# Sums of squares for two RMS norms: eight matmul calls per norm against adds on VectorE and one call

## The chip, the cores and the metric

The kernel runs on all 8 cores of one Trainium2 chip as one launch, with no communication between cores. The time is device microseconds of the slowest core. Each core's TensorE has a granted clock, listed with every run; 1.00 is the higher of its two levels.

## What is computed

The reference is one layer of a streaming encoder: a mixer with retention heads and sparse attention heads, then a squared-ReLU MLP. What matters here is the end of the layer, with its three RMS norms over the model's 1024 features (D), after the mixer's heads have been put together:

```python
def rms_norm(x, gain):
    xf = x.astype(jnp.float32)
    y = xf * lax.rsqrt(jnp.mean(xf * xf, axis=-1, keepdims=True) + EPS)
    return (y * gain.astype(jnp.float32)).astype(x.dtype)
...
    mix = jnp.concatenate([o_ret.astype(x.dtype), o_att.astype(x.dtype)], axis=-1) @ w_out
    h = x + rms_norm(mix, g_post_mix)
    f = rms_norm(h, g_pre_ffn) @ w_up
    f = jnp.square(jax.nn.relu(f)) @ w_down
    y = h + rms_norm(f, g_post_ffn)
```

Everything is float32. Each core has 144 tokens of its own (MINE): 128 of the prompt and the 16 new ones of one running stream.

## The kernel before, in words

The program is written by hand for each engine. Every engine has its own list of instructions, in the order of the source, and they meet at semaphores (`wait_ge`, `then_inc`). The late part works with features on the 128 partitions and tokens along the free dimension, so a vector of 1024 features is 8 chunks (DC) of 128x144.

Its stages on TensorE, in order, are Out (8 blocks, one for each chunk of `mix @ w_out`), Up (32 blocks of `w_up`) and Down (8 chunks of four blocks, `w_down`). A block is one 128x1024 piece of raw float32 weights, landed by a DMA on SP's queue in a ring of 22 places; its 8 matmuls stand in `own_full` (line 1346). The profile shows each float32 matmul as two records with a weight load each, so a block is 16 records.

For the norms, ScalarE squares each finished chunk out of PSUM (line 736 for Out, 756 for Down) into `sq_m` or `sq_y`. VectorE multiplies the same chunk by the norm's gain and keeps it in SBUF (line 1245 into `t_m`, 1295 into `y`). In Out ScalarE also makes `x_up` (739) and, from the scaled chunk, `t_up` (741), with which Up's first block begins before the norm is known. The sum over the partitions is done on TensorE by `summed` (lines 1725 to 1731): the chunk's squares are loaded as weights, a column of ones is the moving operand, and the result is one column in PSUM bank 3. There are two matmuls per call, since 144 tokens need two sets of at most 128 (the second set overlaps the first). Before the change `summed` is called for every chunk, eight times for the first norm and eight times for the last, and adds up in bank 3; the call for chunk i-1 stands behind the block (or the four blocks) of chunk i. The middle norm has one call already (`sq_h`, summed over the chunks by one VectorE reduction, line 1272).

Behind the sum, VectorE makes the mean of squares (`mean_square`, line 1250), GpSimd takes the power -1/2 (777), TensorE spreads the scale to all partitions (`spread_scale`, 1737), and VectorE keeps it (1254) and applies it (1263 and 1265 for h; 1302 and 1304 for y, after which SP sends y out). In Out, five chunks of Up's first block stand on TensorE between the sum and the spreading.

Out uses three PSUM banks in turn: block i, from the fourth on, waits until chunk i-3 has been squared (`m_sq`) and scaled (`m_scaled`). The first halves of its blocks 0 to 2 are done earlier, so these three are half blocks. Down has eight chunks in seven banks; only the last waits for a bank (`d_scaled`). `m_scaled` and `d_scaled` count VectorE's finished instructions, so each wait on them names a position in VectorE's list.

Of the kernel before, what the change touches and what calls it, by code (L numbers as in the profile page):

```python
# [17 lines left out]
P = 128  # L18
D = 1024
DC = D // P  # L20
# [172 lines left out]
def layer_kernel(nc, a, o):  # L193
# [21 lines left out]
    y, sq_y = place_in(region, "y", [P, DC, MINE]), place_in(region, "sq_y", [P, DC, MINE])  # L215
# [16 lines left out]
    ident, pair_ones, ones = place("ident", [P, P]), place("pair_ones", [P, P]), place("ones", [P, P])  # L232
# [40 lines left out]
    sq_m, t_m = place_in(region, "sq_mix", [P, DC, MINE]), place_in(region, "t_mix", [P, DC, MINE])  # L273
    x_up, t_up = place_in(region, "x_for_up", [P, DC, MINE]), place_in(region, "t_for_up", [P, DC, MINE])
    sq_h = t_m[:, 0]
# [39 lines left out]
    with ExitStack() as ctx:  # L315
        sems = {}

        def sem(name):
            if name not in sems:
                sems[name] = ctx.enter_context(nc.semaphore(name))  # L320
            return sems[name]

        wide = [ctx.enter_context(nc.psum_tensor(f"wide{i}", [P, 1024], F32)) for i in range(4)]
        bank = [x[:, 512 * i:512 * (i + 1)] for x in wide for i in range(2)]
# [34 lines left out]
        def raw(b):  # L359
# [45 lines left out]
        m_done, m_sq, m_scaled, h_done = (sem(f"out_{n}") for n in ("proj", "sq", "scaled", "h"))  # L405
        h_sq, h_sum, h_gained = (sem(f"h_{n}") for n in ("sq", "sum", "gained"))

        n_ssq, n_ms, n_scale, n_spread, n_kept = (
            sem(f"late_norms_{n}") for n in ("ssq", "ms", "scale", "spread", "kept"))
        u_done, u_root, f_done = (sem(f"up_{n}") for n in ("proj", "root", "squared"))  # L410
        d_done, d_sq, d_scaled, y_done, y_out = (
            sem(f"dn_{n}") for n in ("proj", "sq", "scaled", "y", "out"))
# [119 lines left out]
        def _(act):  # L532
# [48 lines left out]
            for t in range(TILES):  # L581
                n = rows_of(t)
# [151 lines left out]
            for i in range(DC):  # L734
                act.wait_ge(m_done, i + 1)
                nc.scalar.activation(sq_m[:, i], out_bank(i)[:, 0:MINE], ACT.Square).then_inc(m_sq, 1)
                if i == 0:
                    act.wait_ge(st_out, 32)
                nc.scalar.activation(x_up[:, i], xo[:, i], ACT.Copy, scale=gains[:, 2, i:i + 1]).then_inc(h_gained, 1)
                act.wait_ge(m_scaled, i + 1)  # L740
                nc.scalar.activation(t_up[:, i], t_m[:, i], ACT.Copy, scale=gains[:, 2, i:i + 1]).then_inc(h_gained, 1)
            for c in range(DC):
                act.wait_ge(h_done, c + 1)
# [88 lines left out]
        def _(dve):  # L832
# [409 lines left out]
            dve.wait_ge(st_out, 32)  # L1242
            for i in range(DC):
                dve.wait_ge(m_sq, i + 1)
                nc.vector.tensor_scalar(t_m[:, i], out_bank(i)[:, 0:MINE], gains[:, 1, i:i + 1], None,
                                        ALU.mult).then_inc(m_scaled, 1)

# [8 lines left out]

            mean_square(0)
            keep_scale(0)
            dve.wait_ge(m_scaled, DC)
            dve.wait_ge(h_gained, 2 * DC)  # L1260
            for i in range(0, DC, 2):
                c = slice(i, i + 2)
                nc.vector.tensor_tensor(t_m[:, c], t_m[:, c], repeated(r_post[:], 1, 2), ALU.mult).then_inc(m_scaled, 1)
                dve.wait_ge(m_scaled, DC + i // 2 + 1)
                nc.vector.tensor_tensor(h[:, c], t_m[:, c], xo[:, c], ALU.add).then_inc(h_done, 2)
            u0 = f_root[:, 0, 0]
            dve.wait_ge(u_done, 1)
            nc.vector.tensor_tensor(u0, up_banks(0)[:, 0, 0:MINE], r_post[:], ALU.mult).then_inc(m_scaled, 1)
            dve.wait_ge(m_scaled, DC + 5)
            nc.vector.tensor_tensor(u0, bank[2][:, 0:MINE], u0, ALU.add).then_inc(m_scaled, 1)  # L1270
            dve.wait_ge(h_sq, 2)
            nc.vector.reduce_sum(sq_h, sq_m[:].rearrange("p c n -> p n c"), axis=AXIS_X).then_inc(h_sum, 1)
# [3 lines left out]
            def root(i):  # L1276
                dve.wait_ge(u_done, UP_GROUPS[i][-1] + 1)
                if i == 0:
                    keep_scale(1)
                if i == 0:  # L1280
                    dve.wait_ge(m_scaled, DC + 6)
                    nc.vector.scalar_tensor_tensor(u0, u0, 0.0, r_pre[:], ALU.max, ALU.mult)
                    nc.vector.scalar_tensor_tensor(f_root[:, 0, 1], up_banks(0)[:, 1, 0:MINE], 0.0, r_pre[:], ALU.max,
                                                   ALU.mult).then_inc(u_root, 1)
                    return
                if i >= 2:
                    dve.wait_ge(f_done, i - 1)
                nc.vector.scalar_tensor_tensor(f_root[:, i % 2], up_banks(i)[:, :, 0:MINE], 0.0, repeated(r_pre[:], 1, 2),  # L1288
                                               ALU.max, ALU.mult).then_inc(u_root, 1)
# [2 lines left out]
                root(i)  # L1292
            for n in range(DC):
                dve.wait_ge(d_sq, n + 1)
                nc.vector.tensor_scalar(y[:, n], down_bank(n)[:, 0:MINE], gains[:, 3, n:n + 1], None,  # L1295
                                        ALU.mult).then_inc(d_scaled, 1)
            mean_square(2)
            keep_scale(2)
            dve.wait_ge(d_scaled, DC)
            for i in range(2):  # L1300
                c = slice(4 * i, 4 * i + 4)
                nc.vector.tensor_tensor(y[:, c], y[:, c], repeated(r_last[:], 1, 4), ALU.mult).then_inc(d_scaled, 1)
                dve.wait_ge(d_scaled, DC + i + 1)
                nc.vector.tensor_tensor(y[:, c], y[:, c], h[:, c], ALU.add).then_inc(y_done, 1)

        @block.tensor
        def _(pe):
# [82 lines left out]
            for k in range(TILES):  # L1390
                if k < SUMMED_BY_PE:
                    pe.wait_ge(x_squared, k + 1)
                    for c in range(DC):
                        mm = nc.tensor.matmul(bank[7][:, 32 + k:33 + k], x_sq[:, k % 2, c], ones[:, 0:1], start=c == 0,  # L1394
                                              stop=c == DC - 1)
                    mm.then_inc(ssq, 1)
                else:
                    pe.wait_ge(x_summed, k + 1 - SUMMED_BY_PE)
                    nc.tensor.matmul(bank[7][0:rows_of(k), 32 + k:33 + k], rs[:, tokens(k)], ones[:, 0:1], start=True,
                                     stop=True).then_inc(ssq, 1)  # L1400
# [16 lines left out]
            for t in range(TILES):  # L1417
                pe.wait_ge(v_raw, 1 if t < 4 else 2 if t < 6 else 3)
                mm = nc.tensor.transpose(av_place(t), vT[:, tokens(t)], ident[:])
# [3 lines left out]
            for t in range(TILES):  # L1423
                n = rows_of(t)
                mm = spread(bank[t // 4][:, P * (t % 4):P * (t % 4) + n], rs_col[0:n, t:t + 1])
# [34 lines left out]
            for j in range(0, 16, 2):  # L1460
# [9 lines left out]
                if j == 4:  # L1470
# [3 lines left out]
                    for r in head_rows:  # L1474
                        mm = nc.tensor.matmul(bank[7][r, P:P + LS], iqS[r], kiS[r], start=True, stop=True)
# [7 lines left out]
            for m in range(PAIRS):  # L1483
                own_columns(bank[aq_bank[m]], AQ + m, x_mine).then_inc(q_done, 1)
                if m == 0:
# [3 lines left out]
                                     stop=True).then_inc(s_summed, 1)  # L1489
# [184 lines left out]
            for k, (k0, n) in enumerate(parts):  # L1674
                mm = nc.tensor.transpose(bank[6][0:n, P * k:P * (k + 1)], ps_s[:, k0:k0 + n], ident[:])
# [18 lines left out]
            for m in range(1, PAIRS):  # L1694
# [7 lines left out]
                if m == PAIRS - 1:  # L1702
# [3 lines left out]
                    for p in range(PAIRS):  # L1706
                        out, c0 = spread_place(p // 2), MINE * (p % 2)
                        spread_pair(out[:, c0:c0 + P], scales_wide[0][:, P * p:P * (p + 1)])
                        mm = spread_pair(out[:, c0 + P:c0 + MINE], scales_wide[1][:, P * p:P * (p + 1)])
# [12 lines left out]
                own_full(out_bank(i)[:, 0:MINE], OUT + i, mix, chunks=range(PAIRS))  # L1722


            def summed(squares, n, chunks=DC):

                for k, (first, _) in enumerate(token_sets):
                    mm = nc.tensor.matmul(bank[3][:, k:k + 1], squares[:, first:first + P], ones[:, 0:1], start=n == 0 and k == 0,  # L1728
                                          stop=n == chunks - 1, skip_group_check=True)
                if n == chunks - 1:  # L1730
                    mm.then_inc(n_ssq, 1)

            def spread_scale(i):
                pe.wait_ge(n_scale, i + 1)
# [7 lines left out]
            for i in range(DC):  # L1742
                if i >= 3:
                    pe.wait_ge(m_sq, i - 2)
                    pe.wait_ge(m_scaled, i - 2)
                own_full(out_bank(i)[:, 0:MINE], OUT + i, mix, chunks=range(PAIRS if i < 3 else 0, DC)).then_inc(m_done, 1)
                if i >= 1:
                    pe.wait_ge(m_sq, i)
                    summed(sq_m[:, i - 1], i - 1)
            pe.wait_ge(m_sq, DC)  # L1750
            summed(sq_m[:, DC - 1], DC - 1)
            pe.wait_ge(m_scaled, 6)
            x_ready, t_ready = (lambda c, k=k: pe.wait_ge(h_gained, 2 * c + k) for k in (1, 2))
            own_full(bank[2][:, 0:MINE], UP, x_up, ready=x_ready, chunks=range(5))
            spread_scale(0)
# [2 lines left out]
            for i, units in enumerate(UP_GROUPS):  # L1758
                if i >= 3:
                    pe.wait_ge(u_root, i - 2)  # L1760
                for j, n in enumerate(units):
                    if n == 0:
                        continue
                    own_full(up_banks(i)[:, j, 0:MINE], UP + n, hg,
                             ready=lambda c: pe.wait_ge(h_gained, 2 * DC + c + 1)).then_inc(u_done, 1)
                    if n == 2:
                        pe.wait_ge(h_sum, 1)
                        summed(sq_h, 0, 1)
                    if n == 3:
                        spread_scale(1)  # L1770
            pe.wait_ge(n_kept, 2)
            group_of = [next(i for i, units in enumerate(UP_GROUPS) if n in units) for n in range(FF)]
            for n in range(DC):
                if n == DC - 1:
                    pe.wait_ge(d_scaled, 1)
                for q in range(4):
                    if n == 0:
                        pe.wait_ge(f_done, group_of[DC * (q + 1) - 1] + 1)
                    own_full(down_bank(n)[:, 0:MINE], DOWN + 4 * n + q, f[:, DC * q:DC * (q + 1)], q == 0,
                             q == 3).then_inc(d_done, 1)  # L1780
                if n >= 1:
                    pe.wait_ge(d_sq, n)
                    summed(sq_y[:, n - 1], n - 1)
            pe.wait_ge(d_sq, DC)
            summed(sq_y[:, DC - 1], DC - 1)
            spread_scale(2)


# [72 lines left out]
```

## Time and profile before

| | |
|---|---|
| runs | 437.38, 434.58 and 436.15 us, median 436.15 |
| profiled execution | 437.63 us |
| its span on the slowest core (core 6) | 435.8 us |
| spans of all cores | 428.0 to 435.8 us |
| granted clock, mean over each core | 0.977 (core 6) to 0.994 (core 0) |

The profile is of one execution, on its slowest core. The span runs from the core's first instruction to its last; the execution's own time is longer by what lies around it. In the rows below PE is TensorE's matmuls, PEld its weight loads, DVE is VectorE, ACT is ScalarE and POOL is GpSimd; L1728 is line 1728. A row of the timeline merges neighbours of one kind (x16), and its busy time is a union of overlapping records, so a start-to-start distance tells more of TensorE's pace than a busy time. The brackets at the end of such a row give the idle time of the engine ahead of it and what ended it.

### The profile page before, as it was taken

How to read it: one execution, taken by the hardware profiler on the slowest of the kernel's cores; microseconds unless marked ns; L12 is line 12 of the kernel's file. 1: busy time of each engine (PE TensorE's matmuls, PEld its weight loads, DVE VectorE, ACT ScalarE, POOL GpSimd, SP SyncE). 2: the span in 40 equal slices, each digit the busy share in tenths (PEclk: the TensorE clock that was granted, in tenths of full speed). 3: DMA queues.
4: the chain of work that ended last, by engine and by line, in shares of the span. 5: the costliest groups of instructions: out<-in, count | busy, mean ns of one | idle time of the engine just before them, and what ended most of it. 6: DMA issues, size and time to landing. Idle time of an engine off the chain costs nothing.

```text
span 435.8 us, 7535 instructions; the slowest of 8 cores (428.0 to 435.8 us)
## 1 busy us (share of the span) xinstructions
PE 410.5 (94%) x2912; PEld 358.6 (82%) x2912; DVE 208.8 (48%) x586; ACT 165.5 (38%) x291; POOL 64.6 (15%) x66
## 2 busy tenths in 40 slices
PE   2899969999999999999999988999999999999993
PEld 2688958689888875577776777998999999999993
DVE  0684655789998977787663573115111110000003
ACT  3674353646765656545622463343101110000000
POOL 3493400000111221212123320000000000000000
PEclk9999997999999999999999799999999999999997
DMA  6682585121632110910002992398788877820001
GB/s 187 221 207 67 194 238 193 49 98 43 224 117 79 50 48 5 190 14 2 0 3 71 321 352 104 124 301 311 214 269 271 260 270 261 281 97 2 0 2 54
DMA packets 23451, 63.10 MB, mean 145 GB/s; under 512 B 4712, under 2 KB 8696, under 8 KB 23416
## 3 DMA queue, kind: packets, MB, share of 16 engines
q1 hardware_dynamic: 21088, 60.44, 43.9%
q10 hardware_dynamic: 2328, 2.19, 1.6%
q8 instruction: 23, 0.38, 0.4%
q14 instruction: 12, 0.10, 0.1%
HBM read 61.38 MB, written 1.24 MB: 144 GB/s over the span
## 4 chain that ended last, share of the span: by engine, by line
PE 60%; issue 30%; DMA 4%; DVE 3%; ACT 2%; ACTq 1%; POOLq 0%; POOL 0%; DVEq 0%
PE wide L1310 11%; PE wide L1311 10%; PE wide L1312 10%; PE wide L1333 6%; PE wide L1346 4%; PE wide L1394 2%; DMA w_iw_raw<-in_w_iw 2%; PE wide L1647 2%; PE wide L1332 2%; PE wide L1654 2%; DMA w_raw_early<-in_w_blocks 2%; PE wide L1456 2%; PE wide L1522 2%; PE wide L1539 1%; PE wide L1728 1%
## 5 line engine op out<-in xcount | busy, mean ns | idle before, releaser
L1310 PE MATMUL wide<-w_hi_lo,x_hi_lo 128*128 128x512 f32 (+1 forms) x144 | 57.9, 402 | 0.0
L1311 PE MATMUL wide<-w_hi_lo,x_hi_lo 128*128 128x512 f32 (+1 forms) x144 | 56.9, 395 | 0.0
L1312 PE MATMUL wide<-w_hi_lo,x_hi_lo 128*128 128x512 f32 (+1 forms) x144 | 56.7, 394 | 0.0
L622 ACT ACTIVATE junk<-score,key 128x1024 bf16<-128x1024 f32 x32 | 36.7, 1147 | 19.5 <-DVE key L901 19.3
L1346 PE MATMUL wide<-h_gained,w_raw_x 128*128 128x144 f32 x272 | 34.8, 288 | 0.1
L1333 PE MATMUL wide<-x_hi_lo,w_hi_lo 128*128 128x288 f32 x112 | 31.2, 358 | 3.5 <-issue 3.5
L1346 PEld LDWEIGHTS wide<-h_gained,w_raw_x 128*128 128x128 f32 x272 | 33.8, 190 | 0.6 <-ACT h_gained L744 0.5
L1295 DVE TENSOR_SCALAR y<-wide,gains 128x144 f32<-128x144 f32 x8 | 2.9, 368 | 62.7 <-ACT sq_y L756 62.7
L459 DVE TENSOR_TENSOR w_hi_lo<-w_raw_early,w_hi_lo 128x1024 fp32r<-128x1024 f32 x24 | 29.0, 1214 | 7.9 <-ACT w_hi_lo L455 7.8
L1312 PEld LDWEIGHTS wide<-w_hi_lo,x_hi_lo 128*128 128x128 f32 (+1 forms) x144 | 25.5, 177 | 7.9
L1310 PEld LDWEIGHTS wide<-w_hi_lo,x_hi_lo 128*128 128x128 f32 (+1 forms) x144 | 25.5, 177 | 7.9 <-issue 0.4
L790 POOL TENSOR_TENSOR rot_tmp<-rot_a,rot_b 128x256 f32<-128x256 f32 x14 | 10.4, 745 | 143.6 <-DVE rot_b L1078 143.6
L1311 PEld LDWEIGHTS wide<-w_hi_lo,x_hi_lo 128*128 128x128 f32 (+1 forms) x144 | 25.5, 177 | 6.8
L455 ACT ACTIVATE w_hi_lo<-w_raw_early 128x1024 fp32r<-128x1024 f32 x25 | 26.1, 1049 | 12.0 <-DMA w_raw_early<-in_w_blocks 11.8
L1288 DVE SCALAR_TENSOR_TENSOR f_root<-wide,r_pre 128x288 f32<-128x288 f32 x15 | 6.9, 457 | 47.7 <-PE wide L1346 47.7
L1346 PE MATMUL wide<-f,w_raw_mid 128*128 128x144 f32 x224 | 28.3, 287 | 0.0
L777 POOL TENSOR_TENSOR r_columns<-mean_squares,minus_half 128x2 f32<-128x2 f32 x3 | 2.1, 699 | 173.8 <-DVE mean_squares L1250 173.8
L1346 PEld LDWEIGHTS wide<-f,w_raw_mid 128*128 128x128 f32 x224 | 27.7, 190 | 0.0
L753 ACT ACTIVATE f<-f_root 128x288 f32<-128x288 f32 x16 | 7.0, 443 | 54.2 <-DVE f_root L1288 47.9
L756 ACT ACTIVATE sq_y<-wide 128x144 f32<-128x144 f32 x8 | 2.3, 291 | 62.4 <-PE wide L1346 62.4
L1333 PEld LDWEIGHTS wide<-x_hi_lo,w_hi_lo 128*128 128x128 f32 x112 | 22.3, 204 | 3.8 <-issue 3.7
L1310 PE MATMUL wide<-x_hi_lo,w_hi_lo 128*128 128x264 f32 (+1 forms) x72 | 25.2, 350 | 0.0
(283 smaller groups left out, 860.7 us busy)
## 6 DMA issues: line engine op xcount, KB each, us to landing
w_raw_mid<-in_w_blocks SPq DMA_DIRECT2D x30, 512.0 KB, 6.2
w_raw_early<-in_w_blocks SPq DMA_DIRECT2D x27, 512.0 KB, 4.6
w_raw_x<-in_w_blocks SPq DMA_DIRECT2D x27, 512.0 KB, 5.2
w_raw_late<-in_w_blocks SPq DMA_DIRECT2D x15, 512.0 KB, 5.2
x_in<-in_x_p SPq DMA_DIRECT2D x7, 512.0 KB, 5.9
near<-toeplitz_scratch SPq DMA_DIRECT2D x8, 128.0 KB, 4.9
out_y<-y SPq DMA_DIRECT2D x2, 288.0 KB, 2.2
x_own<-in_x_p SPq DMA_DIRECT2D x1, 512.0 KB, 8.7
```

Of the source, the lines that this page charges most:

```text
L455: nc.scalar.activation(part(0, b), raw(b), ACT.Copy).then_inc(w_hi, 1)
L459: kind.tensor_tensor(part(1, b), raw(b), part(0, b).bitcast(F32), ALU.subtract).then_inc(w_lo[by_pool(b)], 1)
L622: nc.scalar.activation(junk[:], score[:], ACT.Sign, scale=-1.0, bias=limit, accum_out=c_sum[:, 1:2]).then_inc(sl_act, 1)
L790: nc.gpsimd.tensor_tensor(dst[0:n], ra[0:n, i % 2], rb[0:n, i % 2], ALU.add).then_inc(r_rot, 1)
L1310: nc.tensor.matmul(out, lhs[0], rhs[0], start=first, stop=False)
L1311: nc.tensor.matmul(out, lhs[0], rhs[1], start=False, stop=False)
L1312: return nc.tensor.matmul(out, lhs[1], rhs[0], start=False, stop=last)
L1332: nc.tensor.matmul(out[:, 0:n], lo, parts[:, 0, c], start=False, stop=False)
L1333: mm = nc.tensor.matmul(out[:, 0:2 * n].rearrange("p (k n) -> p k n", k=2), hi, parts[:, :, c], start=starts, stop=stops)
L1346: mm = nc.tensor.matmul(out, raw(b)[:, P * c:P * (c + 1)], src[:, c], start=first and c == 0, stop=last and c == DC - 1)
L1394: mm = nc.tensor.matmul(bank[7][:, 32 + k:33 + k], x_sq[:, k % 2, c], ones[:, 0:1], start=c == 0, stop=c == DC - 1)
L1456: mm = nc.tensor.matmul(out, qT[a][r, m], kT[b][r, cols], start=k == 0, stop=k == 2)
```

## The change

For both norms, VectorE adds each chunk's squares to the sum of those before, in place, ahead of the scaling of that chunk: seven adds of 128x144. TensorE calls `summed` once, on the last chunk's tile, which then holds the sum of all eight, behind a wait for the last add. The counts of `m_scaled` and `d_scaled` are renumbered: add i is the 2i-th increment, scale i the (2i+1)-th. `summed` for the middle norm does what it did.

```diff
 # ScalarE, Out
-                act.wait_ge(m_scaled, i + 1)
+                act.wait_ge(m_scaled, 2 * i + 1)
                 nc.scalar.activation(t_up[:, i], t_m[:, i], ACT.Copy, scale=gains[:, 2, i:i + 1]).then_inc(h_gained, 1)
...
 # VectorE, Out
             for i in range(DC):
                 dve.wait_ge(m_sq, i + 1)
+                if i:
+                    dve.wait_ge(m_scaled, 2 * i - 2)
+                    nc.vector.tensor_tensor(sq_m[:, i], sq_m[:, i], sq_m[:, i - 1], ALU.add).then_inc(m_scaled, 1)
                 nc.vector.tensor_scalar(t_m[:, i], out_bank(i)[:, 0:MINE], gains[:, 1, i:i + 1], None,
                                         ALU.mult).then_inc(m_scaled, 1)
...
             mean_square(0)
             keep_scale(0)
-            dve.wait_ge(m_scaled, DC)
+            dve.wait_ge(m_scaled, 2 * DC - 1)
...
 # VectorE, Down
             for n in range(DC):
                 dve.wait_ge(d_sq, n + 1)
+                if n:
+                    dve.wait_ge(d_scaled, 2 * n - 2)
+                    nc.vector.tensor_tensor(sq_y[:, n], sq_y[:, n], sq_y[:, n - 1], ALU.add).then_inc(d_scaled, 1)
                 nc.vector.tensor_scalar(y[:, n], down_bank(n)[:, 0:MINE], gains[:, 3, n:n + 1], None,
                                         ALU.mult).then_inc(d_scaled, 1)
...
 # TensorE
-            def summed(squares, n, chunks=DC):
+            def summed(squares):
 
                 for k, (first, _) in enumerate(token_sets):
-                    mm = nc.tensor.matmul(bank[3][:, k:k + 1], squares[:, first:first + P], ones[:, 0:1], start=n == 0 and k == 0,
-                                          stop=n == chunks - 1, skip_group_check=True)
-                if n == chunks - 1:
-                    mm.then_inc(n_ssq, 1)
+                    mm = nc.tensor.matmul(bank[3][:, k:k + 1], squares[:, first:first + P], ones[:, 0:1], start=True, stop=True)
+                mm.then_inc(n_ssq, 1)
...
             for i in range(DC):
                 if i >= 3:
                     pe.wait_ge(m_sq, i - 2)
-                    pe.wait_ge(m_scaled, i - 2)
+                    pe.wait_ge(m_scaled, 2 * (i - 3) + 1)
                 own_full(out_bank(i)[:, 0:MINE], OUT + i, mix, chunks=range(PAIRS if i < 3 else 0, DC)).then_inc(m_done, 1)
-                if i >= 1:
-                    pe.wait_ge(m_sq, i)
-                    summed(sq_m[:, i - 1], i - 1)
-            pe.wait_ge(m_sq, DC)
-            summed(sq_m[:, DC - 1], DC - 1)
-            pe.wait_ge(m_scaled, 6)
+            pe.wait_ge(m_scaled, 2 * DC - 2)
+            summed(sq_m[:, DC - 1])
...
-                        summed(sq_h, 0, 1)
+                        summed(sq_h)
...
-                if n >= 1:
-                    pe.wait_ge(d_sq, n)
-                    summed(sq_y[:, n - 1], n - 1)
-            pe.wait_ge(d_sq, DC)
-            summed(sq_y[:, DC - 1], DC - 1)
+            pe.wait_ge(d_scaled, 2 * DC - 2)
+            summed(sq_y[:, DC - 1])
             spread_scale(2)
```

## Rows read from the trace of the kernel before

**Rows 1.** The page's first part: busy time, share of the span, instructions.

```profile
PE 410.5 (94%) x2912; PEld 358.6 (82%) x2912; DVE 208.8 (48%) x586; ACT 165.5 (38%) x291; POOL 64.6 (15%) x66
```

**Rows 2.** Busy time by stretch, core 6: us, PE, PEld, DVE, ACT, POOL, clock, DMA.

```profile
306.00:362.00 56.00, 56.00 (x460) 56.00 (x459) 7.21 (x18) 6.56 (x15) 0.00 (x0) 1.00 0.80 258
362.00:430.00 68.00, 66.86 (x548) 66.59 (x546) 3.53 (x11) 2.77 (x9) 0.69 (x1) 1.00 0.28 92
```

**Rows 3.** Timeline of the end of Out: start us, us, engine, line, operation.

```profile
288.29 2.02 PEld L1346 LDWEIGHTS wide<-mix,w_raw_mid 128*128 128x128 f32 x16
...
290.25 0.54 PEld L1728 LDWEIGHTS wide<-ones,sq_mix 128*128 128x128 f32 x4
...
290.70 2.02 PEld L1346 LDWEIGHTS wide<-mix,w_raw_mid 128*128 128x128 f32 x16
...
292.65 1.18 PEld L1728 LDWEIGHTS wide<-ones,sq_mix 128*128 128x128 f32 x8
...
292.97 0.29 ACT L736 ACTIVATE sq_mix<-wide 128x144 f32<-128x144 f32 x1 [1.26 <-PE wide L1346]
...
293.30 0.37 DVE L1245 TENSOR_SCALAR t_mix<-wide,gains 128x144 f32<-128x144 f32 x1 [2.04 <-ACT sq_mix L736]
...
293.76 1.28 PEld L1346 LDWEIGHTS wide<-x_for_up,w_raw_x 128*128 128x128 f32 x10
```

**Rows 4.** Timeline of Down and the end.

```profile
369.45 7.91 PEld L1346 LDWEIGHTS wide<-f,w_raw_mid 128*128 128x128 f32 x64
...
377.29 0.54 PEld L1728 LDWEIGHTS wide<-ones,sq_y 128*128 128x128 f32 x4
...
377.75 7.90 PEld L1346 LDWEIGHTS wide<-f,w_raw_mid 128*128 128x128 f32 x64
...
385.58 0.54 PEld L1728 LDWEIGHTS wide<-ones,sq_y 128*128 128x128 f32 x4
...
427.01 1.18 PEld L1728 LDWEIGHTS wide<-ones,sq_y 128*128 128x128 f32 x8
...
427.33 0.29 ACT L756 ACTIVATE sq_y<-wide 128x144 f32<-128x144 f32 x1 [8.00 <-PE wide L1346]
427.66 0.37 DVE L1295 TENSOR_SCALAR y<-wide,gains 128x144 f32<-128x144 f32 x1 [7.92 <-ACT sq_y L756]
428.32 0.16 DVE L1250 TENSOR_SCALAR mean_squares<-wide 128x2 f32<-128x2 f32 x1 [0.29 <-PE wide L1728]
```

**Rows 5.** The chain that ended last, in order of time, end of Out.

```profile
292.94 0.34 PE wide L1728 x4
...
293.32 0.60 PE wide L1728 x4
```

**Rows 6.** Groups by shape, 275 to 436 us: count, busy us, mean ns, idle before.

```profile
L1728 PEld LDWEIGHTS wide<-ones,sq_mix 128*128 128x128 f32 x32 | 4.3, 191 | 0.1
...
L741 ACT ACTIVATE t_for_up<-t_mix,gains 128x144 f32<-128x144 f32 x8 | 3.3, 415 | 1.1 <-DVE t_mix L1245 0.2
...
L1263 DVE TENSOR_TENSOR t_mix<-t_mix,r_post 128x288 f32<-128x288 f32 x4 | 1.8, 454 | 0.0
...
L1270 DVE TENSOR_TENSOR f_root<-wide,f_root 128x144 f32<-128x144 f32 x1 | 0.3, 308 | 0.0
```

**Rows 7.** Busy time by stretch in Down, columns as in rows 2.

```profile
386.00:390.00 4.00, 4.00 (x34) 4.00 (x35) 0.37 (x1) 0.19 (x1) 0.00 (x0) 1.00 0.02 5
```

**Rows 8.** Timeline of TensorE: the starts after those two waits.

```profile
65.99 0.58 PE L1333 MATMUL wide<-x_hi_lo,w_hi_lo 128*128 128x288 f32 x1 [3.52 <-issue]
...
303.90 0.61 PE L1728 MATMUL wide<-ones,t_mix 128*128 128x1 f32 x4 [0.81 <-DVE t_mix L1272]
```

**Rows 9.** Busy time by stretch, around two waits of TensorE, columns as in rows 2.

```profile
64.00:68.00 4.00, 2.01 (x9) 2.04 (x10) 3.93 (x10) 1.26 (x2) 0.00 (x0) 0.57 1.03 305
68.00:72.00 4.00, 4.00 (x22) 4.00 (x22) 2.45 (x6) 1.46 (x3) 0.00 (x0) 0.57 0.44 166
303.00:304.00 1.00, 0.19 (x2) 0.10 (x1) 0.84 (x1) 0.00 (x0) 0.00 (x0) 1.00 0.69 279
```

More of the change, by code:

```diff
@@ L1263, in _ @@
                 nc.vector.tensor_tensor(t_m[:, c], t_m[:, c], repeated(r_post[:], 1, 2), ALU.mult).then_inc(m_scaled, 1)
-                dve.wait_ge(m_scaled, DC + i // 2 + 1)
+                dve.wait_ge(m_scaled, 2 * DC + i // 2)
                 nc.vector.tensor_tensor(h[:, c], t_m[:, c], xo[:, c], ALU.add).then_inc(h_done, 2)
@@ L1268, in _ @@
             nc.vector.tensor_tensor(u0, up_banks(0)[:, 0, 0:MINE], r_post[:], ALU.mult).then_inc(m_scaled, 1)
-            dve.wait_ge(m_scaled, DC + 5)
+            dve.wait_ge(m_scaled, 2 * DC + 4)
             nc.vector.tensor_tensor(u0, bank[2][:, 0:MINE], u0, ALU.add).then_inc(m_scaled, 1)
@@ L1280, in root @@
                 if i == 0:
-                    dve.wait_ge(m_scaled, DC + 6)
+                    dve.wait_ge(m_scaled, 2 * DC + 5)
                     nc.vector.scalar_tensor_tensor(u0, u0, 0.0, r_pre[:], ALU.max, ALU.mult)
@@ L1298, in _ @@
             keep_scale(2)
-            dve.wait_ge(d_scaled, DC)
+            dve.wait_ge(d_scaled, 2 * DC - 1)
             for i in range(2):
@@ L1302, in _ @@
                 nc.vector.tensor_tensor(y[:, c], y[:, c], repeated(r_last[:], 1, 4), ALU.mult).then_inc(d_scaled, 1)
-                dve.wait_ge(d_scaled, DC + i + 1)
+                dve.wait_ge(d_scaled, 2 * DC + i)
                 nc.vector.tensor_tensor(y[:, c], y[:, c], h[:, c], ALU.add).then_inc(y_done, 1)
```

## The prediction

> **What bounds the kernel now.** I read the page's first part, then busy time by stretch, then the timeline of the two stages that the change touches. TensorE is busy for 94% of the span and VectorE for 48% [rows 1]. That is a mean over the whole program, so the question is what holds in the stages touched. In the late ones TensorE has no gap: from 306 to 362 us it is busy for all 56.00 us, and from 362 to 430 us for 66.86 of 68.00, while VectorE and ScalarE have under 8 us of work in each [rows 2]. Out (to about 293 us) and Down (362 to 428 us) are a row of weight loads at a fixed pace with the squares' sums between them. In the timeline look at start times, since busy times of loads and matmuls overlap. In Out a block of 16 records starts at 288.29, the sum behind it at 290.25, the next block at 290.70, so 1.96 us are the block and 0.45 the sum [rows 3]. In Down a chunk without a sum ahead of it starts at 369.45 and the sum behind it at 377.29, so 7.84 us for 64 records. With a sum ahead the period is 385.58 - 377.29 = 8.29 us, so the sum again costs 0.45 [rows 4]. Nothing else is on that path: ScalarE squares chunk n-1 while TensorE multiplies chunk n, so the sums don't wait for their squares.
>
> The end of each stage is different. Here TensorE has nothing left but sums. The last block's loads end at 292.65, eight records of L1728 follow (two calls), and the next matmul's load is at 293.76 [rows 3]. The chain splits these: the call for chunk 6 takes 0.34 us from 292.94 and the call for chunk 7 starts at 293.32 [rows 5], 0.06 us behind the end of the last square (292.97 + 0.29 = 293.26) [rows 3]. So chunk 6's call lies inside the wait for chunk 7's square and costs nothing now. Down ends in the same way at 427.01, with the square at 427.33 [rows 4].
>
> **What goes.** Each norm has eight calls, four records each, 32 loads [rows 6]. Seven calls per norm go. Six of them (chunks 0 to 5) stand between blocks and cost 0.45 us; the seventh (chunk 6) was covered. That is 2 x 6 x 0.45 = 5.4 us. The price of a call is taken from periods, so the semaphore waits that go with it are in it.
>
> First I show the row: a record with one moving column costs 0.45 / 4 = 0.11 us, a record with 144 columns 7.84 / 64 = 0.12 us [rows 4]. So the short ones are nearly as dear as the long ones. The Trainium skill's page "TensorE: Matmul & The Clock Gate" (in Part 1, "Wait — 56ns, not 53.3ns?") says that matmuls can start some 25 ns apart however few columns they have. By that a call would cost an estimated 0.10 us and the twelve 1.2 us. The same page's section "LDWEIGHTS (loading the stationary operand)" lets a load's time go with its 128 columns, an estimated 0.43 us for four. The row stands with the second rule, and I keep 0.45.
>
> **What is added, in the stream.** Seven adds per norm on VectorE, 128x144 float32, both inputs in SBUF. The nearest row is L1270, the same size with one input in PSUM: 308 ns; above it lies L1263, twice the size and all in SBUF: 454 ns [rows 6]. The add can't be below nothing, since it is an instruction more. I take 0.31. For chunks 1 to 6 it lies beside matmuls, but only if the ring of three banks in Out holds. An add stands ahead of the scale of its chunk on VectorE; behind the scale wait ScalarE's t_for_up and TensorE's block three chunks on. Per chunk this is square 0.29, add 0.31, scale 0.37 [rows 3], t_for_up 0.42 [rows 6] and some 0.1 between engines: 1.5 us. The new period is 1.96, so each chunk leaves 0.47 us. The three half blocks at the start of Out come every 0.98 us (half of 1.96) and let ScalarE fall behind by up to 0.5 us each; the ring gives TensorE two chunks of leave, and block 3 onward pays this back. If the cover went, the period could be no longer than the loop of 1.5 us, which is under 1.96 anyway. The added waits of VectorE on its own semaphore name instructions two back, which are done by then. In Down the period is 7.84 us and the cover is not in question. No DMA is moved, and nothing on SP's or POOL's queue.
>
> **What is added, at the two ends.** Chunk 7's add comes between its square and the only sum, with TensorE idle and nothing to cover it. VectorE starts 0.04 us behind the square (293.26 to 293.30) [rows 3], adds for 0.31, and TensorE starts 0.06 later, as it does now behind ScalarE. So the sum comes 0.35 us later relative to the last block, in each norm: 0.7 us. From both sides: 0.30 (the add at 0.26) to 0.50 (the add as long as the 454 ns form) each. What is queued behind TensorE's new wait is the first block of Up after Out (it could have run, so TensorE does idle), and after Down only the scale's spreading. The scale of chunk 7 (0.37 us) now runs behind the add. It ends before the sum of some 0.60 us [rows 5] does, so the mean of squares isn't delayed again. From the sum on, the power on POOL, the spreading and the stage behind keep their distances: TensorE still has the same five chunks of x_for_up to cover POOL with.
>
> **The sum.** -5.4 + 0.7 = -4.7 us. The profiled execution took 437.63 us (span 435.8), so it would take 432.9. It was 1.5 us above the median of the runs shown, 436.15; off the median the time is 431.5 us, 1.1% less. All cores run the same late stages, so the slowest should gain as much as the others.
>
> **Rivals.**
> - *Only one half arrives* (436.15 - 2.35 = 433.8). A faster Out could meet weights that have not landed, or the bank ring could take back what Out gains. For it: the loop on ScalarE and VectorE fills 1.5 of 1.96 us. Against it: the weights run far ahead, for in Down the DMA has gone quiet by 386 us (share 0.02) while TensorE multiplies until 427 [rows 4, 7], and in Up the DMA share is 0.80 [rows 2].
> - *The removed calls were cheaper.* The chain puts 0.34 us to a call in the stream [rows 5]. The other 0.11 would then belong to the change of block and stay: 12 x 0.34 - 0.7 = 3.4 us, 432.8 off the median. Against it: the 7.84 us from 369.45 to 377.29 hold changes of block and of chunk without a call [rows 4]. By the 25 ns of the Trainium skill's page "TensorE: Matmul & The Clock Gate" (section as above) it would go further, to an estimated 12 x 0.10 - 0.7 = 0.5 us, 435.7; the same period speaks against that.
> - *The clock falls at the end of Out*, the case on the other side. There TensorE would idle or work on short records for some 1.3 us instead of 1.0 (292.94 to 293.32 + 0.60) [rows 5], just ahead of Up. After a wait of 3.52 us [rows 8] the granted clock did fall, 2.4 to 1.2 GHz, to a mean of 0.57 in both stretches from 64 to 72 us, so for about 8 x 0.43 / 0.5 = 6.9 us [rows 9]. A microsecond at the lower level loses at most 0.5. Were it low from the end of Out through the waits to 306 us, 13 us, this would cost up to 6.5 us and the time would be 431.5 + 6.5 = 438.0; it decides from 4.7 / 0.5 = 9.4 us at the lower level. Against it: after the wait of 0.81 us at 303 us [rows 8], with 0.19 of a microsecond busy, the clock stayed at 1.00 [rows 9], and that wait with its short records (0.81 + 0.61) is as long as the new one. The denser stream alone is no reason: Up has no short records from 306 on and keeps 1.00 [rows 2].
>
> **How the numbers follow.** The forecast has 0.82, one half 0.11, cheaper calls 0.03, the clock 0.04. About 1% is what a measurement of this kernel can tell from no change (the three runs lie from 434.58 to 437.38). The forecast's 1.07% lies just beyond that line, 0.3 us on the faster side, so of its 0.82 I give 0.52 to faster by over 1% and 0.29 to within 1%, and 0.01 to luck the other way. One half (0.5%) and the cheaper calls go to within 1%, and of the clock 0.02 to each of within and slower. So faster 0.52, same 0.45, slower 0.03. For the range, the terms give 431.2 (0.46 a call and ends of 0.30 each: -5.5 + 0.6) to 431.9 (0.44 and 0.50: -5.3 + 1.0). Below goes the scatter of the runs (434.58 lies 1.6 under their median), and above, the range reaches 1 us past the half gain of 433.8: 429.5 to 434.8.
>
> **What would show it.** L1728 (its successor) with four records per norm in place of 32 (the middle norm has four already); in Out blocks starting every 1.96 us and in Down every 7.84, without L1728 between; 14 adds of about 0.31 us on VectorE; at both ends the sum's first matmul some 0.41 us behind the last square in place of 0.06; granted clock 1.00 through 293 to 428 us; the stretch from the first block of Out to the last instruction shorter by 4.7 us. I am wrong if the periods stay above 2.0 or 7.9 us, if an add takes over 0.5 us, if TensorE waits for m_scaled before the blocks of Out, or if the clock falls at 293 us.

## The result, and the profile after

The kernel after takes 0.9905 of the time before (95% interval 0.9876 to 0.9933): medians of 432.75 us after and 437.28 before, 14 runs each. That is 4.5 us between the medians; the forecast was 4.7 us and a time of 431.5. Three of the 28 runs were far slower than the rest (494.82 and 454.63 us before, 451.2 after) and are left out of the ratio, and in the profiled execution of e6 below cores 4 and 5 ran at a lower clock throughout Up and Down, so e6 is read on the other six.

The page of the profile after, first the span, then busy time:

```profile
span 430.6 us, 7451 instructions; the slowest of 8 cores (423.5 to 430.6 us)
...
PE 406.3 (94%) x2856; PEld 354.6 (82%) x2856; DVE 211.5 (49%) x600; ACT 165.4 (38%) x291; POOL 64.5 (15%) x66
```

TensorE has 56 records less (14 calls of four), VectorE 14 instructions more, and TensorE's share of the span is what it was [rows 1]. The slowest core's span fell by 5.2 us, more than the change gave, because this core reached Out 0.6 us earlier than the slowest core of the execution before. So I measure the change on a piece that begins at the same instruction in every kernel: the *late stretch*, from the start of the first square of Out (L736) to the start of the last add into y. Before, this is 278.53 to 432.56, 154.03 us; on the eight cores of that execution it lies between 154.01 and 154.03. After, it is 277.96 to 427.30, 149.34 us, on core 0, and 149.34 to 149.35 on five cores of eight. The gain is 4.69 us.

The timeline of the end of Out in the kernel after (columns as in rows 3):

```profile
287.76 0.29 ACT L736 ACTIVATE sq_mix<-wide 128x144 f32<-128x144 f32 x1 [0.60 <-PE wide L1352]
...
288.08 0.31 DVE L1247 TENSOR_TENSOR sq_mix<-sq_mix 128x144 f32<-128x144 f32 x1 [1.37 <-ACT sq_mix L736]
...
289.72 0.29 ACT L736 ACTIVATE sq_mix<-wide 128x144 f32<-128x144 f32 x1 [0.60 <-PE wide L1352]
...
290.04 0.31 DVE L1247 TENSOR_TENSOR sq_mix<-sq_mix 128x144 f32<-128x144 f32 x1 [1.37 <-ACT sq_mix L736]
290.26 0.36 DVE L1248 TENSOR_SCALAR t_mix<-wide,gains 128x144 f32<-128x144 f32 x1
290.40 0.52 PEld L1734 LDWEIGHTS wide<-ones,sq_mix 128*128 128x128 f32 x4 [0.94 <-DVE sq_mix L1247]
290.40 0.61 PE L1734 MATMUL wide<-ones,sq_mix 128*128 128x1 f32 x4 [0.72 <-DVE sq_mix L1247]
...
290.84 1.28 PEld L1352 LDWEIGHTS wide<-x_for_up,w_raw_x 128*128 128x128 f32 x10
...
291.04 0.16 DVE L1253 TENSOR_SCALAR mean_squares<-wide 128x2 f32<-128x2 f32 x1 [0.42 <-PE wide L1734]
```

Two squares stand 289.72 - 287.76 = 1.96 us apart, in place of 2.40 (a block and a call) [rows 3]. Behind the last square the order is new: square to 290.01, add from 290.04, the sum's first load and matmul at 290.40, so 0.39 us behind the square in place of 0.06 [rows 3, 5]. The brackets of L1734 name the add as what TensorE waited for; its matmuls stood idle for 0.72 us.

The same in Down (columns as in rows 4):

```profile
366.53 15.75 PEld L1352 LDWEIGHTS wide<-f,w_raw_mid 128*128 128x128 f32 x128
...
374.69 0.29 ACT L756 ACTIVATE sq_y<-wide 128x144 f32<-128x144 f32 x1 [7.55 <-PE wide L1352]
375.02 0.31 DVE L1300 TENSOR_TENSOR sq_y<-sq_y 128x144 f32<-128x144 f32 x1 [7.47 <-ACT sq_y L756]
...
382.53 0.29 ACT L756 ACTIVATE sq_y<-wide 128x144 f32<-128x144 f32 x1 [7.55 <-PE wide L1352]
...
421.73 0.29 ACT L756 ACTIVATE sq_y<-wide 128x144 f32<-128x144 f32 x1 [7.55 <-PE wide L1352]
422.06 0.31 DVE L1300 TENSOR_TENSOR sq_y<-sq_y 128x144 f32<-128x144 f32 x1 [7.25 <-ACT sq_y L756]
...
422.42 0.52 PEld L1734 LDWEIGHTS wide<-ones,sq_y 128*128 128x128 f32 x4 [0.94 <-DVE sq_y L1300]
...
423.06 0.16 DVE L1253 TENSOR_SCALAR mean_squares<-wide 128x2 f32<-128x2 f32 x1 [0.42 <-PE wide L1734]
...
424.05 0.62 PE L1741 MATMUL wide<-ident,r_columns 128*128 128x128 f32 x4 [1.02 <-POOL r_columns L777]
```

128 records now run as one row, and the period is 382.53 - 374.69 = 7.84 us. From the start of the last square to the mean of squares it takes 423.06 - 421.73 = 1.33 us; it was 428.32 - 427.33 = 0.99 [rows 4]. Busy time and clock at the end of Out and in Up and Down (columns as in rows 2):

```profile
290.00:293.00 3.00, 2.60 (x22) 2.60 (x23) 1.02 (x4) 0.72 (x3) 0.71 (x1) 1.00 1.03 422
293.00:302.00 9.00, 8.08 (x61) 7.42 (x60) 6.22 (x13) 4.03 (x10) 0.14 (x1) 1.00 0.91 333
302.00:358.00 56.00, 56.00 (x460) 56.00 (x459) 7.15 (x17) 6.56 (x15) 0.55 (x1) 1.00 0.80 256
358.00:422.00 64.00, 63.70 (x520) 63.48 (x519) 4.35 (x14) 2.74 (x9) 0.00 (x0) 1.00 0.31 104
```

### The profile page after: what moved, and what is told of

Read it like the earlier page. It is cut to its first block, busy times and chain, and to the rows that moved or that the text cites. A ratio compares the mean times of both kernels' runs of the same rounds, so it can differ in the third digit from the quotient of the medians.

```text
span 430.6 us, 7451 instructions; the slowest of 8 cores (423.5 to 430.6 us)
## 1 busy us (share of the span) xinstructions
PE 406.3 (94%) x2856; PEld 354.6 (82%) x2856; DVE 211.5 (49%) x600; ACT 165.4 (38%) x291; POOL 64.5 (15%) x66
## 3 DMA queue, kind: packets, MB, share of 16 engines
HBM read 61.38 MB, written 1.24 MB: 145 GB/s over the span
## 4 chain that ended last, share of the span: by engine, by line
PE 61%; issue 29%; DMA 4%; DVE 3%; ACT 2%; ACTq 1%; POOLq 0%; POOL 0%; DVEq 0%
PE wide L1316 11%; PE wide L1317 10%; PE wide L1318 10%; PE wide L1339 6%; PE wide L1352 4%; PE wide L1400 2%; PE wide L1653 2%; PE wide L1660 2%; PE wide L1338 2%; DMA w_iw_raw<-in_w_iw 2%; DMA w_raw_early<-in_w_blocks 2%; PE wide L1462 2%; PE wide L1528 2%; PE wide L1545 1%; ACTq L536 1%
## 5 line engine op out<-in xcount | busy, mean ns | idle before, releaser
L1300 DVE TENSOR_TENSOR sq_y<-sq_y 128x144 f32<-128x144 f32 x7 | 2.2, 309 | 51.0 <-ACT sq_y L756 51.0
```

## The experiments

Each was read by the late stretch on all eight cores, and by the distance of squares. e4, e7 and e8 ran once and e6 twice, so for these four there is no ratio of whole times.

**One norm at a time.** e1 is the kernel after with Down as it was, e2 the kernel before with Down changed. The edit of e2 (that of e1 is its mirror):

```diff
+                if n:
+                    dve.wait_ge(d_scaled, 2 * n - 2)
+                    nc.vector.tensor_tensor(sq_y[:, n], sq_y[:, n], sq_y[:, n - 1], ALU.add).then_inc(d_scaled, 1)
...
-                if n >= 1:
-                    pe.wait_ge(d_sq, n)
-                    summed(sq_y[:, n - 1], n - 1)
-            pe.wait_ge(d_sq, DC)
-            summed(sq_y[:, DC - 1], DC - 1)
+            pe.wait_ge(d_scaled, 2 * DC - 2)
+            summed(sq_y[:, DC - 1], 0, 1)
```

> Only the first norm (Out) is changed; the last norm keeps its eight calls. The late stretch is taken from the start of the first square of Out to the start of the last add into y: 154.0 us in the kernel before (278.53 to 432.56), 149.3 in the kernel after (277.96 to 427.30). Theory (six calls per norm at 0.45 us against one add of 0.35 at the end, and the rest of the stage just moves up): half of the gain, 2.35 us, so a late stretch of 151.7 us, blocks of Out every 1.96 us and chunks of Down every 8.29. Rival (Out gives its gain back in waits on weights or at the middle norm): a late stretch of 154.0, with new idle time of TensorE in Up. Ratio to the kernel before by the theory 0.9946, by the rival 1.000.

> Only the last norm (Down) is changed; Out keeps its eight calls. Theory: the other half, 2.35 us, a late stretch of 151.7 us, chunks of Down every 7.84 us and blocks of Out every 2.41. Rival (Down is held by something else than TensorE once the calls are gone): periods of Down between 7.84 and 8.29 and a late stretch of 152.5 to 154.0 us. Ratio by the theory 0.9946.

Measured: late stretches of 151.68 to 151.69 us for e1 and 151.67 to 151.69 for e2. The halves are 2.35 us each and add up to the whole. Squares of Out stand 1.96 us apart in e1 and 2.41 in e2; those of Down 8.29 and 7.84. In the whole time a half is at the edge of what can be told from no change: 0.9973 (0.9939 to 1.0007) and 0.996 (0.9933 to 0.9986). Both rivals fall: nothing that Out gains is given back in Up, and with the calls gone Down runs at the pace of TensorE's records.

**The calls twice.** The kernel before with ten calls more:

```diff
                     summed(sq_m[:, i - 1], i - 1)
+                    if 2 <= i < DC - 1:
+                        summed(sq_m[:, i - 1], i - 1)
...
                     summed(sq_y[:, n - 1], n - 1)
+                    if 2 <= n < DC - 1:
+                        summed(sq_y[:, n - 1], n - 1)
```

> The kernel before, with the calls for chunks 1 to 5 made twice in each norm, ten calls more; so the squares of these chunks count twice in the sums. Theory (a call costs 0.45 us wherever it stands in the stream): 4.5 us more, a late stretch of 158.5 us, blocks of Out every 2.86 and chunks of Down every 8.74 us, ratio 1.010. Rival (the 0.45 us hold a part that belongs to the change of block and not to the call, with 0.34 for the call itself): 3.4 us more, a late stretch of 157.4, periods of 2.75 and 8.63 us. By the 25 ns between starts of the Trainium skill's page "TensorE: Matmul & The Clock Gate" (Part 1) the ten would cost an estimated 1.0 us.

Measured: 158.48 to 158.50 us, 4.46 more for ten calls, so 0.446 each; ratio 1.013 (1.0056 to 1.0204). The timeline of Down:

```profile
386.96 0.98 PEld L1728 LDWEIGHTS wide<-ones,sq_y 128*128 128x128 f32 x8
...
387.87 4.22 PEld L1346 LDWEIGHTS wide<-f,w_raw_x 128*128 128x128 f32 x34
```

Eight records take 0.91 us from load to next load. No change of block was added here, so the whole 0.45 us belong to the call, and the chain's 0.34 us for a call [rows 5] is a division of overlapping records, not a price.

**What a call's 0.45 us are.** Three kernels change what a call loads, for chunks 1 to 5 of each norm. e7 leaves out the second set of tokens (two records per call), e4 loads 32 columns in place of 128, e8 makes e4's call twice, as e3 does with the whole one:

```diff
 # e7
-                for k, (first, _) in enumerate(token_sets):
+                for k, (first, _) in enumerate(token_sets[:1] if 1 <= n <= DC - 3 else token_sets):
 # e4, e8
-                    mm = nc.tensor.matmul(bank[3][:, k:k + 1], squares[:, first:first + P], ones[:, 0:1], start=n == 0 and k == 0,
+                    some = 32 if 1 <= n <= DC - 3 else P
+                    mm = nc.tensor.matmul(bank[3][0:some, k:k + 1], squares[:, first:first + some], ones[:, 0:1], start=n == 0 and k == 0,
```

> The kernel before, with one matmul (128 tokens) in place of two in the calls for chunks 1 to 5 of each norm, so two records per call in place of four; the squares of the 16 tokens of the second set are left out there. Theory (each record of a 128-column load costs 0.11 us, and the call has no other price): a call of 0.22 to 0.23 us, blocks of Out every 2.18, chunks of Down every 8.06 us, late stretch 154.0 - 10 x 0.225 = 151.8 us. Rival (a call costs something by itself, a wait or a switch of operands, whatever its records): periods above 2.25 and 8.12 us.

> The kernel before, with weight loads of 32 columns in place of 128 in the calls for chunks 1 to 5 of each norm; the squares of the other tokens of these chunks are left out of the sums. The number of calls, matmuls and waits stays. Theory A (the load of 128 columns sets the price of a call, and goes with its columns): a call of some 0.11 us in place of 0.45, blocks of Out every 2.07 us, chunks of Down every 7.95, and a late stretch of 154.0 - 10 x 0.34 = 150.6 us. Theory B (each record costs 0.11 us whatever it loads, or the waits of the call are the price): periods of 2.41 and 8.29 us and 154.0 us as before.

> As the run with narrow loads (32 columns in the calls for chunks 1 to 5; the squares of the other tokens of these chunks are left out), but each of these calls is made twice, so that the second one follows loads of its own shape; these 32 tokens' squares count twice. With one narrow call the periods were 2.37 (Out) and 8.25 us (Down), 153.7 us in all. Theory A (a narrow record costs 0.05 us or less, and the rest of the narrow call's price is paid once at the change between 128 and 32 columns): 0.1 to 0.2 us more per call, periods of 2.5 to 2.6 and 8.35 to 8.47, a late stretch of 154.8 to 155.9 us. Theory B (a record costs 0.10 us whatever it loads): 0.41 more, 2.78 and 8.66, a late stretch of 157.8 us.

e7 gave 151.78 to 151.80 us and periods of 2.18 and 8.06: half the records, half the price. e4 gave 153.68 to 153.70 us with periods of 2.37 and 8.25, close to theory B and far from A; read alone, it says that the width of a load hardly matters. The timeline shows that two things cancel (e4 first, then e8):

```profile
374.67 7.90 PEld L1346 LDWEIGHTS wide<-f,w_raw_mid 128*128 128x128 f32 x64
...
382.71 0.20 PEld L1729 LDWEIGHTS wide<-ones,sq_y 128*32 128x32 f32 x4
```

```profile
387.38 0.33 PEld L1729 LDWEIGHTS wide<-ones,sq_y 128*32 128x32 f32 x8
...
387.72 7.89 PEld L1346 LDWEIGHTS wide<-f,w_raw_x 128*128 128x128 f32 x64
```

The block of e4 begins its loads at 374.67 and would be through them at 374.67 + 7.84 = 382.51, but the first narrow load starts at 382.71: 0.20 us are lost ahead of a load of another shape, and in the row of 128 columns there is no such gap. e8 measures the narrow records without this: the second call adds 8.38 - 8.25 = 0.13 us (154.94 to 154.96 us in all), 0.03 per record, where one of 128 columns takes 0.11. So theory A holds for the record (a quarter of the columns, 0.28 of the time), and the first narrow call costs 0.41 - 0.13 = 0.28 us besides. In e3 the second of two like calls cost no less than the first, so this is not the price of a first call; I take it for the change of shape, of the load and of what is written together, which these runs don't part. With one call per chunk narrower loads would have saved little of the sums' price.

**The last add.** e5 is the kernel after without the add of chunk 7; TensorE sums chunks 0 to 6 while it would wait, and chunk 7 by itself:

```diff
-                if i:
+                if 0 < i < DC - 1:
                     dve.wait_ge(m_scaled, 2 * i - 2)
...
-            pe.wait_ge(m_scaled, 2 * DC - 2)
-            summed(sq_m[:, DC - 1])
+            pe.wait_ge(m_scaled, 2 * DC - 4)
+            summed(sq_m[:, DC - 2], 0, 2)
+            pe.wait_ge(m_sq, DC)
+            summed(sq_m[:, DC - 1], 1, 2)
```

> The kernel after, but chunk 7 isn't added: VectorE adds chunks 0 to 6, TensorE sums that tile while ScalarE squares chunk 7, and a second call sums chunk 7's own squares into the same column. Theory (the last add stands uncovered between the last square and the sum, 0.34 us in each norm, and the call for chunks 0 to 6 lies in TensorE's wait for the last square): the mean of squares starts 0.99 us behind the start of the last square as in the kernel before, in place of 1.33, and the late stretch falls from 149.34 to 148.65 us; ratio to the kernel before 0.988 to 0.989. Rival (the second call costs what the add cost, or the middle of the program waits elsewhere for the 0.34 us of Out): 149.0 to 149.4 us.

> The kernel after, unchanged, beside the others on one chip: a late stretch of 149.3 us, ratio to the kernel before 0.989 to 0.991.

Measured: 148.66 to 148.67 us on six cores of eight (148.77 and 148.85 on two), 149.34 to 149.36 for the kernel after on six cores (149.76 and 149.78 on two). The timeline of e5 at the end of Down:

```profile
420.39 1.18 PEld L1734 LDWEIGHTS wide<-ones,sq_y 128*128 128x128 f32 x8
...
420.71 0.29 ACT L756 ACTIVATE sq_y<-wide 128x144 f32<-128x144 f32 x1 [7.55 <-PE wide L1352]
...
421.70 0.16 DVE L1253 TENSOR_SCALAR mean_squares<-wide 128x2 f32<-128x2 f32 x1 [0.29 <-PE wide L1734]
```

The mean of squares stands 0.99 us behind the last square again, and 0.34 us per norm come back, which is the price of the last add. The ratios, 0.9898 (0.9871 to 0.9925) for e5 and 0.9918 (0.9889 to 0.9947) for the kernel after beside it, can't tell 0.7 us apart; the traces can.

**A long wait at the end of Out.** The rival of the clock made stronger, by two reductions on VectorE ahead of the last add:

```diff
                     dve.wait_ge(m_scaled, 2 * i - 2)
+                    if i == DC - 1:
+                        nc.vector.reduce_sum(hg[:, 0], sq_m[:, 0:6].rearrange("p c n -> p n c"), axis=AXIS_X)
+                        nc.vector.reduce_sum(hg[:, 1], sq_m[:, 0:6].rearrange("p c n -> p n c"), axis=AXIS_X)
                     nc.vector.tensor_tensor(sq_m[:, i], sq_m[:, i], sq_m[:, i - 1], ALU.add).then_inc(m_scaled, 1)
```

> The kernel after with two reductions of 128x864 on VectorE (results unused) ahead of the last add of Out, 0.75 x 2.10 = 1.58 us each, so that TensorE's wait at the end of Out grows from 0.7 to some 3.9 us. Theory (the wait costs its own length and the clock holds): a late stretch of 149.3 + 3.2 = 152.5 us, granted clock 1.00. Rival (the clock falls ahead of Up, as it did after a wait of 3.5 us earlier in the program, for some 6.9 us at half): 152.5 + up to 3.4 = 156 us, with less than 1.00 in the stretch that follows.

On cores 0 to 3 the late stretch is 153.49, 153.97, 154.38 and 153.34 us, on cores 6 and 7 153.35 and 152.93. The timeline and the stretches of core 0:

```profile
288.74 0.61 PE L1737 MATMUL wide<-ones,sq_mix 128*128 128x1 f32 x4 [3.75 <-DVE sq_mix L1250]
...
289.18 1.94 PEld L1355 LDWEIGHTS wide<-x_for_up,w_raw_x 128*128 128x128 f32 x10
```

```profile
285.00:289.00 4.00, 0.26 (x3) 0.26 (x3) 3.62 (x4) 0.59 (x3) 0.00 (x0) 1.00 1.00 352
289.00:294.00 5.00, 5.00 (x30) 5.00 (x30) 1.75 (x5) 0.85 (x3) 0.71 (x1) 0.66 0.73 232
294.00:300.00 6.00, 5.61 (x45) 5.29 (x43) 4.38 (x8) 3.59 (x9) 0.00 (x0) 1.00 0.50 162
```

The wait grew from 0.72 to 3.75 us, so the wait alone gives 149.35 + 3.03 = 152.4. The other 0.5 to 2.0 us come with the clock, which on core 0 fell to 0.66 on average in the 5 us after the wait and was back at 1.00 behind them; the ten loads behind the sum took 1.94 us there and 1.28 in the kernel after. My theory, that the clock holds, falls for such a wait, and the rival's mechanism is there, at under two thirds of the price I had put on it (3.4 us).

## Why the prediction was right, and where it was off

- **What bounds the stages.** Right. TensorE's row of records set Out and Down, and with the calls gone both run at the pace read ahead of time (1.96 and 7.84 us). e1 and e2 show this for each stage by itself.
- **What goes: twelve calls of 0.45 us.** Right in number and price. e3 measured 0.446 by adding calls, the trace after by taking them away: the squares of Out and Down are together 14.44 - 11.76 + 57.56 - 54.88 = 5.36 us nearer. That chunk 6's call cost nothing shows in e5, where a call stands in its place again and costs nothing. The rule of the Trainium skill's page "TensorE: Matmul & The Clock Gate" (section "LDWEIGHTS (loading the stationary operand)"), by which a load's time goes with its columns, agrees with e7 and e8: 0.11 us a record at 128 columns, 0.03 at 32. By the 25 ns between starts in Part 1 of the same page the ten calls of e3 would have cost an estimated 1.0 us; they cost 4.46.
- **What is added, in the stream.** Right: 308 ns per add in Out and 309 in Down, TensorE never waited for `m_scaled` ahead of a block, and Out's period is TensorE's own. The loop that I put at 1.5 us was shorter: while ScalarE was behind, at the half blocks, two squares stood 1.24 us apart. I had added the links one behind the other and left x_for_up out. In the trace x_for_up runs beside the add, the scale starts 0.22 us behind the start of an add of 0.31, and the next square starts 0.32 us behind the start of a t_for_up of 0.41.
- **What is added, at the ends: 0.35 us each.** Right: 1.33 - 0.99 = 0.34 in both, and e5 took it back.
- **The clock.** Right at the end of Out (1.00 from 290 to 422 us on core 0, and on the other seven in the same stages), and off at one place that the prediction had not asked about: the end of Down. On three of eight cores the clock fell to its lower level before the last spreading had ended. On core 4 of the kernel after, the same four records that take 0.62 us on core 0 took:

```profile
419.79 1.04 PE L1741 MATMUL wide<-ident,r_columns 128*128 128x128 f32 x4 [1.03 <-POOL r_columns L777]
```

  The clock there (columns as in rows 2):

```profile
420.00:421.00 1.00, 0.83 (x4) 0.72 (x4) 0.13 (x1) 0.00 (x0) 0.00 (x0) 0.50 0.00 0
```

  Ahead of it TensorE had waited for the add, done four short records and waited for POOL. The late stretch is 149.78 us there, 0.43 longer than on core 0, and 149.57 and 149.58 on cores 7 and 5. So the gain is 4.25 to 4.69 us, by core. Of the kernels that call in Down as before (the kernel before, e1, e3, e4, e7, e8), none of 48 cores shows it; of the kernel after, its repeat and e5, 7 of 24 do, and of e2 and the six cores of e6, which end as the kernel after does, none of 14. The traces show what parts these cores. In every kernel the clock falls at the end of the program on every core that is read here, 2.1 to 5.4 us behind the start of the last square. The spreading runs from 1.98 to 2.59 us behind it in the kernel before and, with the add ahead, from 2.32 to 2.94 in the kernel after. A core is late where its fall comes 0.2 us or more ahead of the spreading's end: at 2.23, 2.54 and 2.57 us on cores 4, 5 and 7 of the kernel after, at 2.97 or later on the other five. So the last add also moves the spreading towards the fall. That is not the whole cause, as in e5 the spreading is back at 1.98 and two cores, which fall at 2.27 and 2.37, are late all the same; why the fall comes sooner on one core than on another stays open.
- **The size.** The measured ratio, 0.9905, is a little nearer to 1 than the forecast's 0.9893 (431.5 / 436.15), which lies inside its interval. As measured it is a gain of just under 1%, on the side of that line to which I had given the smaller chance (0.45 against 0.52); the interval reaches across the line, so the runs don't settle the side. The time itself, 432.75, lies 1.25 us above 431.5, mostly because the three runs that I started from had a median of 436.15 and the fourteen have 437.28.

## What to carry to other kernels

A matmul with one moving column is not small if it brings its own 128-column weight load: in a stage where TensorE runs without gaps it costs nearly as much as one of 144 columns (0.11 against 0.12 us a record), and its price is read from the distance of starts with and without it, not from busy time or from the chain. Adds on a half-idle engine are free as long as they end before the busy engine needs what stands behind them; the last one is not, and it can be left out and its tile summed by the engine that would otherwise wait, as in e5. Two executions are best compared on a piece of the program that begins and ends at the same instructions on every core.

## What the runs showed of the hardware

- The late stretch repeats to 0.02 us on all eight cores where the clock doesn't fall ahead of the last spreading's end (154.01 to 154.03 before, 151.68 to 151.69 in e1), while the same cores reach Out up to 7.8 us apart (270.72 to 278.53 before). So nearly the whole scatter between cores comes from ahead of Out. At least a part of it is the clock. On core 0 of the kernel after it was near its lower level for 6 us ahead of Out (columns as in rows 2), where the profiled core of the kernel before ran the same matmuls at 1.00. Over the eight cores of the kernel before the clock stood at its lower level for 0 to 13.7 us ahead of Out, none on core 0, which reaches Out first, and 13.7 on core 6, which reaches it last. What makes it fall on one core and not on another was not tried.

```profile
264.00:270.00 6.00, 6.00 (x53) 5.25 (x52) 0.70 (x4) 0.22 (x1) 0.00 (x0) 0.52 0.07 22
```

- A call with loads of 32 columns between loads of 128 costs some 0.28 us besides its four records (e4 against e8), more than the 0.13 us of these.
